# Mixture-of-experts stages: alternating last down products, one-hot matrix from the ranks, last two weight loads behind the stored rows

## The chip, the cores and the metric
The kernel runs on one core of one Trainium2 chip. The metric is the device time of one execution in microseconds. The parts that matter here are TensorE (PE, matrix products, with its weight loads shown as PEld), VectorE (DVE), ScalarE (ACT), GpSimd (POOL), SyncE (SP, which here only issues transfers) and the 16 DMA engines that they share.

## What is computed
Two transformer-like blocks run one after the other over 256 tokens (plus 256 context tokens in the second) of width 1024, all in fp32. The second block has two layers, and each ends in a routed mixture of 32 experts. That is the part that the change touches:

```python
g_idx  = argmax(h @ grp_w + grp_b)              # one of 4 groups
e_logit = (h @ exp_w + exp_b)[group g_idx]      # its 8 experts
top_v, top_i = top_k(e_logit, 2)
w = g_prob * softmax(top_v)                     # the two weights
# tokens sorted by expert, padded to blocks
y = (silu(x @ w_gate[e]) * (x @ w_up[e])) @ w_down[e]    # per block
out[token] += y * w
```

Layer 0 routes 512 tokens, layer 1 routes 256. Each expert has a gate and an up matrix of 1024x512 and a down matrix of 512x1024: three loads of 2 MB.

## The kernel before
**The order of a layer.** `route(l)` finds each token's two experts and their places. `experts(l)` runs over blocks of 64 rows, two blocks to a turn; there are 17 turns in layer 0 and 16 in layer 1 for these inputs. `combine(l)` gathers each token's two rows of results, weights them and adds them to the residual. Each engine has its own version of the three functions, and semaphores join them. Nothing is planned by a scheduler: each engine's order is the order of its code.

**Routing.** VectorE works on one small table `rt` in a chain of small operations, each waiting for its predecessor. It copies the logits from PSUM (L1580), finds the group, the two experts and the 0/1 matrix M of chosen experts (L1601). PE then counts the rank of each token within its expert with `before` and all-ones matrices (L703, one product for each pair of token tiles), and the number of tokens per expert (L709). After that PE runs 24 (layer 0) or 16 (layer 1) filler products (`keep_busy`, L580). VectorE meanwhile computes the two weights (L1604 to L1608), then the blocks and destinations (L1612 to L1635), then in `rows` (L1557, L1560) the one-hot matrix that picks the first turn's tokens, then the plan of blocks and experts that the other engines read from memory (L1645 to L1655) and `rows_to` (L1658 to L1661), the row addresses for scattering results (`y_to`). Then `experts` starts on VectorE.

**A turn.** PE multiplies the token rows with the one-hot matrix (`turn_tokens`, L724). VectorE copies the result (`tokens`, L1675, once per block). PE does gate and up of a block together (`up`, L737), ScalarE the silu (L1211), VectorE the product (`gated`, L1683). PE transposes it (`turn_hidden`, L747), VectorE copies that (L1689), and PE does the down product (`down`, L760). Its matmuls alternate between the left and right half of the columns of the array. In the first turn VectorE also has the late destinations to compute (L1696 to L1706), and at the head of each loop turn the next one-hot matrix (L1709, L1557, L1560), ahead of `gated`.

**The loads.** SP issues all weight loads into a ring of slots (L458), in an order written out by hand. A gate and up pair waits until the earlier `up` on its slot is done (`m_full`); a down load waits until the down product that last used its slot is done (`y_full`). At the end of a layer come gate and up of the last turn's second block, then its two down matrices. In layer 0 SP then waits for the last down product and issues the next layer's loads.

**The last turn.** PE does `turn_hidden` of block 0, `up` of block 1, `last_down(0)`, `turn_hidden` of block 1, the transposes of the weighted one-hot matrix (L809), `last_down(1)`. Here block s fills columns 64s to 64s+63 of the array, all of its matmuls in that half. The results of this turn stay on the chip. All earlier ones go to `y_rows` in memory: most by a scatter of GpSimd (L2014), the last few by ScalarE's stores (L1234). When the stores have landed, ScalarE raises `y_all` (L1251), and GpSimd starts the gathers (L2021), two for each of the 4 (layer 0) or 2 (layer 1) tiles of 128 tokens, 4 KB per token. VectorE weights them (L1737, L1738), and PE adds all up (L818, L824, opened by L834).

Of the kernel before, what the change touches and what calls it, by code (L numbers as in the profile page):

```python
# [22 lines left out]
P = 128  # L23
D = 1024
# [116 lines left out]
def build(nc, a):  # L141

    ctx = ExitStack()
    with ctx:
# [248 lines left out]
        def _(sp_):  # L393
# [55 lines left out]
            def moe(l):  # L449
# [69 lines left out]
                gate_up(tl, b0)  # L519
                down(tl, 0, a0)  # L520
# [21 lines left out]
        def _(pe):  # L542
# [130 lines left out]
            def route(l):  # L673
# [38 lines left out]
            def experts(l):  # L712
# [55 lines left out]
                keep_busy(24 - 8 * l)  # L768
# [21 lines left out]
                def last_down(s):  # L790

                    pe.wait_ge(r["landed"][3 * s + 2], 16 * tl + 16)
                    pe.wait_ge(r["m_act"], 2 * tl + 2)
                    pe.wait_ge(r["hT"], 2 * tl + (s + 1))
                    wd = mslot(3 * s + 2, MJ, D)
                    for f in range(MJ):
                        off = (f % 2) * P + (f // 2) * B
                        for n in range(2):
                            ins = pe.matmul(T[s * B:(s + 1) * B, 4 + n, :], hT[:, s, off:off + B],  # L799
                                            wd[:, f, n * 512:(n + 1) * 512], start=(f == 0), stop=(f == MJ - 1))  # L800
                    ins.then_inc(r["y_full"], 1)
# [9 lines left out]
                last_down(1)  # L811
# [314 lines left out]
        def _(act):  # L1126
# [59 lines left out]
            def route(l):  # L1186
# [8 lines left out]
                A(rt[:, 512:512 + 5 * tt], rt[:, 512:512 + 5 * tt], ACT.Exp).then_inc(r["gx"], 1)  # L1195

            def experts(l):
# [216 lines left out]
        def _(dve):  # L1414
# [148 lines left out]

            def route(l):
# [101 lines left out]
            def experts(l):  # L1666
                t0 = first_turn(dve, l)
                dve.wait_ge(r["planned"], l + 1)
                tl = final_turn(dve, l, t0)

                def tokens(i, s):

                    if s == 0:
                        dve.wait_ge(r["tr"], i + 1)
# [397 lines left out]
```

## Time and profile before

| | us |
|---|---|
| runs: median (lowest to highest) | 2310.65 (2310.13 to 2315.69) |
| profiled execution | 2310.76 |
| its span, first to last instruction | 2308.9 |
| PE busy | 2164.5 (94%) |
| VectorE busy | 861.7 (37%) |
| ScalarE busy | 360.1 (16%) |
| GpSimd busy | 78.4 (3%) |
| mean granted clock of TensorE | 0.984 of full |
| bytes moved by DMA | 628.44 MB, 272 GB/s over the span |

The page divides the span into 40 slices of 57.7 us; a digit is a busy share in tenths. The expert stages lie at about 1050 to 1562 us (layer 0) and 1805 to 2282 us (layer 1). The times in timelines are microseconds from the first instruction. PE's busy time counts matmuls that overlap once, and includes fillers.

### The profile page before, as it was taken

The page shows a single profiled execution, that of the slowest core. Times are in us where ns is not written, and L with a number is a line of the kernel's source. Part 1 is how long each engine was busy: PE and PEld are TensorE (multiplying, and loading weights), DVE is VectorE, ACT ScalarE, POOL GpSimd, SP SyncE. Part 2 cuts the span into 40 slices and gives each one's busy share as a digit, 9 for nine tenths or more (in the row PEclk, how much of TensorE's full clock was granted, in tenths as well). Part 3 has the DMA queues.
Part 4 walks back from the last instruction along what each step waited for, and adds up shares of the span by engine and source line. Part 5 has one row for each costly group of instructions (what it writes and reads, how often), then busy time and mean ns, then how long its engine had stood idle before and what let it go on. Part 6 is the DMA issues. An engine that isn't in the chain of part 4 may idle for free. (4 is left out here: it accounts for less than half of the span.)

```text
span 2308.9 us, 27509 instructions
## 1 busy us (share of the span) xinstructions
PE 2164.5 (94%) x10712; PEld 1342.4 (58%) x10712; DVE 861.7 (37%) x1822; ACT 360.1 (16%) x690; POOL 78.4 (3%) x83
## 2 busy tenths in 40 slices
PE   8999999979999999999999999999999998998896
PEld 7888887658888854545444444436557433333333
DVE  3466664043666659533111111123453411111112
ACT  3311112041111140330000000003122100000001
POOL 0000000000000010000000000010000000000000
PEclk9999999999999999999999999999999999999998
DMA  8557667411666683235999999995222699999994
GB/s 281 219 183 254 218 218 255 155 64 59 233 222 251 234 278 116 109 146 212 426 426 427 427 425 426 392 408 198 73 109 84 259 425 425 425 426 426 426 381 165
DMA packets 134545, 628.44 MB, mean 272 GB/s; under 512 B 8374, under 2 KB 13526, under 8 KB 100560
## 3 DMA queue, kind: packets, MB, share of 16 engines
q1 hardware_dynamic: 122112, 595.90, 65.0%
q0 software_dynamic: 10224, 27.19, 3.4%
q10 hardware_dynamic: 2144, 4.46, 0.5%
q8 instruction: 43, 0.70, 0.1%
q14 instruction: 22, 0.18, 0.0%
HBM read 606.41 MB, written 30.41 MB: 276 GB/s over the span
## 5 line engine op out<-in xcount | busy, mean ns | idle before, releaser
L737 PE MATMUL T<-ring,S 128*64 128x512 f32 x2112 | 489.2, 618 | 61.3 <-DMA ring<-in_exp_w_up 59.5
L737 PEld LDWEIGHTS T<-ring,S 128*64 128x64 f32 x2112 | 153.1, 141 | 350.4 <-issue 338.3
L621 PE MATMUL T<-X,ring 128*128 128x256 f32 x1536 | 337.6, 379 | 0.7 <-ACT X L1139 0.7
L621 PEld LDWEIGHTS T<-X,ring 128*128 128x128 f32 x1536 | 290.9, 190 | 40.7 <-issue 1.6
L1463 DVE SCALAR_TENSOR_TENSOR S<-ring,cs,S 128x512 f32<-128x512 f32 x336 | 229.7, 748 | 0.0
L760 PE MATMUL T<-ring,S 128*64 128x512 f32 x992 | 223.5, 592 | 0.0
L1683 DVE TENSOR_TENSOR S<-S,T 128x256 f32<-128x256 f32 x66 | 27.8, 421 | 458.9 <-ACT S L1211 458.9
L557 PE MATMUL T<-ring 128*128 128x256 f32 (+1 forms) x624 | 192.5, 468 | 2.4 <-ACT ring L1177 1.4
L724 PE MATMUL T<-S 128*128 128x128 f32 x1600 | 184.3, 275 | 1.7 <-DVE S L1560 1.7
L629 PE MATMUL T<-S,ring 128*128 128x256 f32 x768 | 176.1, 382 | 10.2 <-DVE S L1491 10.2
L724 PEld LDWEIGHTS T<-S 128*128 128x128 f32 x1600 | 181.2, 192 | 2.7 <-DVE S L1560 1.5
L629 PEld LDWEIGHTS T<-S,ring 128*128 128x128 f32 x768 | 143.9, 190 | 43.6 <-DVE S L1491 25.0
L557 PEld LDWEIGHTS T<-ring 128*128 128x128 f32 x624 | 117.6, 190 | 75.9 <-issue 60.4
L760 PEld LDWEIGHTS T<-ring,S 128*64 128x64 f32 x992 | 72.1, 137 | 140.8 <-issue 140.8
L1211 ACT ACTIVATE S<-T 128x256 f32<-128x256 f32 x66 | 25.4, 384 | 728.0 <-PE T L737 728.0
L557 PE MATMUL T<-X,ring 128*128 128x256 f32 x512 | 112.8, 383 | 10.9 <-DMA X<-in_xT 10.6
L557 PEld LDWEIGHTS T<-X,ring 128*128 128x128 f32 x512 | 98.1, 192 | 25.3 <-DMA X<-in_xT 10.6
L1477 DVE SCALAR_TENSOR_TENSOR S<-T,vec,S 128x255 f32<-128x255 f32 x192 | 79.3, 476 | 70.6 <-ACT S L1151 70.6
L1675 DVE COPY S<-T 128x512 f32<-128x512 f32 x66 | 45.2, 688 | 160.2 <-PE T L724 160.2
L1151 ACT ACTIVATE S<-T,vec 128x256 f32<-128x256 f32 x96 | 49.0, 560 | 316.7 <-PE T L621 316.7
L2014 POOL DMA_INDIRECT y_rows<-S,rows_to x56 | 55.6, 992 | 1255.4 <-ACTq L1221 1219.7
L1689 DVE COPY S<-T 128x256 f32<-128x256 f32 x66 | 28.1, 425 | 178.5 <-PE T L747 172.1
(298 smaller groups left out, 1604.5 us busy)
## 6 DMA issues: line engine op xcount, KB each, us to landing
ring<-in_exp_w_gate SPq DMA_DIRECT2D x66, 2048.0 KB, 15.8
ring<-in_exp_w_up SPq DMA_DIRECT2D x66, 2048.0 KB, 24.1
ring<-in_exp_w_down SPq DMA_DIRECT2D x66, 2048.0 KB, 22.5
ring<-in_ffn_w_up SPq DMA_DIRECT2D x24, 2048.0 KB, 12.7
ring<-in_mod_w SPq DMA_DIRECT2D x24, 2048.0 KB, 7.9
ring<-in_ffn_w_down SPq DMA_DIRECT2D x12, 2048.0 KB, 7.9
y_rows<-zb POOLq DMA_DIRECT2D x4, 3072.0 KB, 27.0
ring<-in_kv_w SPq DMA_DIRECT2D x4, 2048.0 KB, 13.1
```

The lines of the kernel that those rows point to most:

```text
L557: ins = pe.matmul(bank(u + m // per)[:, (m % per) * width:(m % per + 1) * width], w[:, k, (m0 + m) * P:(m0 + m + 1) * P], rhs(k), start=(k ...
L621: ins = pe.matmul(T[:, m % 2, h * S:(h + 1) * S], w[:, k, m * P:(m + 1) * P], x1[:, k, :], start=(k == 0), stop=(k == KT - 1))
L629: ins = pe.matmul(T[:, 4 + d // 2, (d % 2) * S:(d % 2 + 1) * S], wd[:, m, d * P:(d + 1) * P], gT[:, m % 2, :], start=False, stop=False, sk ...
L724: ins = pe.matmul(T[:, 6 + k // 4, (k % 4) * P:(k % 4 + 1) * P], hrow[:, t, k * P:(k + 1) * P], onehot[:, t, :], start=(t == 0), stop=(t = ...
L737: ins = pe.matmul(T[c * B:(c + 1) * B, s, :].rearrange("p (g n) -> p g n", g=2), xgT[:, k, s * B:(s + 1) * B], w[:, :, k * CH + c * 256:k ...
L760: ins = pe.matmul(T[n * B:(n + 1) * B, 4 + s, :], hT[:, s, off:off + B], wd[:, f, n * 512:(n + 1) * 512], start=(f == 0), stop=(f == MJ - 1))
L1151: A(hab[:, m % 2, h, :], T[:, m % 2, h * S:(h + 1) * S], ACT_F, scale=vec[:, ds(i * 8 + (VEC["ffn_conv_w"] + cw), 1)], bias=vec[:, ds(i * ...
L1463: ins = STT(out=macc[:, j, v, :], in0=w, scalar=sc, in1=macc[:, j, v, :], op0=ALU.mult, op1=ALU.add)
L1477: return STT(out=hab[:, b, h, shift:S], in0=T[:, b, h * S:(h + 1) * S - shift], scalar=vec[:, ds(i * 8 + (VEC["ffn_conv_w"] + cw), 1)], in ...
L1675: V.tensor_copy(xgT[:, :, s * B:(s + 1) * B], T[:, 6:8, :].rearrange("p a (k n) -> p (a k) n", k=4)[:, :, s * B:(s + 1) * B])\
L1689: V.tensor_copy(hT[:, s, :], T[:, 2, 0:256]).then_inc(r["hT"], 1)
L2014: pool.indirect_dma_start(y_halves, bass.IndirectOffsetOnAxis(ap=rows_to[:, b:b + 1], axis=0), yb[:, b % 2, :], None, bounds_check=2 * B * ...
```

## The change
1. `experts` on SP: a wait for `y_all` ahead of the last turn's two down loads, in both layers.
2. `route` on PE: the ranks come from one product with `before` over all token tiles and one product with all ones for each distance between tiles, 4 in place of 10 products in layer 0 and 2 in place of 3 in layer 1.
3. `experts` on PE: the fillers ahead of the first `turn_tokens` are gone; ten fillers stand ahead of the last `up`. The transposes for the weights and `turn_hidden` of block 1 come before both last downs. Of these, two matmuls of block 0 come first, behind a wait for its weights; then, behind a wait for the weights of block 1, the matmuls of the two blocks alternate.
4. `route` on VectorE: no copy of the logits, the group is read from PSUM. The first one-hot matrix is made right after the ranks, from the first 64 ranks of the two first experts, in two operations. The token copies of the first turn move from `experts` into `route`: in layer 0 behind the plan, in layer 1 ahead of it. The five operations for the weights move behind both. The table for ScalarE's exponential moves to columns 992 on.
5. `experts` on ScalarE: the copy of the transposed weights comes before the last turn's results.

```diff
@@ SP, experts
                 gate_up(tl, b0)
+                sp_.wait_ge(r["y_all"], l + 1)
                 down(tl, 0, a0)
                 down(tl, 1, b0)
@@ PE, route
-                for t in range(tt):
-                    for s in range(t + 1):
-                        ins = pe.matmul(bank(u)[:, t * NE:(t + 1) * NE], tabv("before", P) if s == t else ones,
-                                        m_[:, s, :], start=(s == 0), stop=(s == t))
+                pe.matmul(bank(u)[:, 0:tt * NE], tabv("before", P), rt[:, 0:tt * NE], start=True, stop=False,
+                          skip_group_check=True)
+                for d in range(1, tt):
+                    ins = pe.matmul(bank(u)[:, d * NE:tt * NE], ones, rt[:, 0:(tt - d) * NE], start=False,
+                                    stop=(d == tt - 1), skip_group_check=True)
@@ PE, experts
-                keep_busy(24 - 8 * l)
...
                 turn_hidden(tl, 0)
+                keep_busy(10, 3)
                 up(tl, 1, 3, second, tl + 1)
-                last_down(0)
-                turn_hidden(tl, 1)
                 pe.wait_ge(r["gw"], l + 1)
                 for t in range(TT[l]):
                     ins = pe.transpose(T[:, 3, t * P:(t + 1) * P], onehot[:, t, :], ident)
                 ins.then_inc(r["gw_full"], 1)
-                last_down(1)
+                turn_hidden(tl, 1)
+                pe.wait_ge(r["landed"][2], 16 * tl + 16)
+                pe.wait_ge(r["m_act"], 2 * tl + 2)
+                pe.wait_ge(r["hT"], 2 * tl + 1)
+                order = [(f, n) for f in range(MJ) for n in range(2)]
+                for f, n in order[0:2]:
+                    last_down(0, f, n)
+                pe.wait_ge(r["landed"][5], 16 * tl + 16)
+                pe.wait_ge(r["hT"], 2 * tl + 2)
+                for j in range(8):
+                    if j + 2 < 8:
+                        last_down(0, *order[j + 2])
+                    last_down(1, *order[j])
@@ ACT, experts
                 gate(tl, 1)
+                act.wait_ge(r["gw_full"], l + 1)
+                A(gwT[:, 0:TT[l] * P], T[:, 3, 0:TT[l] * P], ACT.Copy).then_inc(r["gw_out"], 1)
                 act.wait_ge(r["y_full"], 2 * tl + 3)
...
-                act.wait_ge(r["gw_full"], l + 1)
-                A(gwT[:, 0:TT[l] * P], T[:, 3, 0:TT[l] * P], ACT.Copy).then_inc(r["gw_out"], 1)
@@ DVE, route
-                ins = V.tensor_copy(lg, bank(u, tt * 36).rearrange("p (t e) -> p t e", t=tt))
-                ins.then_inc(free[u % 4], 1)
-                read(dve, u)
-                G, E = lg[:, :, 0:4], lg[:, :, 4:36]
+                lgp = bank(u, tt * 36).rearrange("p (t e) -> p t e", t=tt)
+                G, E = lgp[:, :, 0:4], lg[:, :, 4:36]
...
-                dve.wait_ge(r["gx"], l + 1)
-                own(V.tensor_reduce(gp, ge, AX.X, ALU.add))
...
+                u = u0[f"rank{l}"]
+                got(dve, u)
+                t0 = first_turn(dve, l) if l else 0
+                slot1 = rt[:, 704:704 + 2 * tt].rearrange("p (t e) -> p t e", t=tt)
+                STT(out=slot1, in0=bank(u, n).rearrange("p (t e) -> p t e", t=tt)[:, :, 0:2], scalar=1.0,
+                    in1=M[:, :, 0:2], op0=ALU.add, op1=ALU.mult).then_inc(r["oh_own"], 4)
+                dve.wait_ge(r["oh_own"], t0 * 5 + (4 - l))
+                V.tensor_tensor(onehot[:, 0:tt, :].rearrange("p t (e j) -> p t e j", e=2),
+                                tab[:, TAB["iota"] + 1:TAB["iota"] + 1 + B].unsqueeze(1).unsqueeze(1)
+                                .to_broadcast([P, tt, 2, B]),
+                                slot1.unsqueeze(3).to_broadcast([P, tt, 2, B]), ALU.is_equal).then_inc(r["oh"], 1)
...
-                rows(l, first_turn(dve, l) if l else None, -l)
+                if l == 1:
+                    tokens(t0, 0)
+                    tokens(t0, 1)
...
                 V.tensor_copy(plan[0:1, l, 0:nb_ + 1], fl).then_inc(r["planned"], 1)
+                if l == 0:
+                    tokens(t0, 0)
+                    tokens(t0, 1)
+                dve.wait_ge(r["gx"], l + 1)
+                own(V.tensor_reduce(gp, ge, AX.X, ALU.add))
...
@@ DVE, experts
-                tokens(t0, 0)
-                tokens(t0, 1)
```

## Rows read from the trace of the kernel before

**Rows 1.** The page: DMA's busy tenths by slice; the costliest group.

```profile
DMA  8557667411666683235999999995222699999994
...
L737 PE MATMUL T<-ring,S 128*64 128x512 f32 x2112 | 489.2, 618 | 61.3 <-DMA ring<-in_exp_w_up 59.5
```

**Rows 2.** Timeline, layer 0's routing: start, us, engine, line, operation, [idle before, releaser].

```profile
1027.73 0.31 DVE L1580 COPY rt<-T 128x144 f32<-128x144 f32 x1 [4.02 <-PE T L686]
...
1033.76 2.42 PE L703 MATMUL T<-rt,tab 128*128 128x32 f32 x20 [0.70 <-DVE rt L1601]
...
1037.18 0.19 DVE L1612 COPY rt<-T 128x32 f32<-128x32 f32 x1 [2.14 <-PE T L709]
...
1044.13 0.35 DVE L1560 SCALAR_TENSOR_TENSOR S<-tab,rt,S 128x128 f32<-128x128 f32 x1
...
1044.62 7.38 PE L724 MATMUL T<-S 128*128 128x128 f32 x64 [0.68 <-DVE S L1560]
...
1052.05 1.29 DVE L1675 COPY S<-T 128x512 f32<-128x512 f32 x2 [4.18 <-PE T L724]
1052.88 7.09 PE L737 MATMUL T<-ring,S 128*64 128x512 f32 x32 [0.88 <-DVE S L1675]
...
1060.49 0.42 DVE L1683 TENSOR_TENSOR S<-S,T 128x256 f32<-128x256 f32 x1 [1.65 <-ACT S L1211]
```

**Rows 3.** Timeline of layer 1's routing, the same columns.

```profile
1796.97 0.85 PE L703 MATMUL T<-rt,tab 128*128 128x32 f32 x6 [1.46 <-DVE rt L1601]
...
1803.12 0.29 DVE L1557 TENSOR_SCALAR S<-tab,rt 128x128 f32<-128x128 f32 x1 [0.70 <-DVE rt L1635]
...
1804.43 3.84 PE L724 MATMUL T<-S 128*128 128x128 f32 x32 [1.02 <-DVE S L1560]
...
1807.03 0.18 DVE L1661 CAST rows_to<-rt 128x28 int32<-128x28 f32 x1
1808.38 1.29 DVE L1675 COPY S<-T 128x512 f32<-128x512 f32 x2 [1.18 <-PE T L724]
...
1813.77 0.35 DVE L1560 SCALAR_TENSOR_TENSOR S<-tab,rt,S 128x128 f32<-128x128 f32 x1
...
1816.68 0.42 DVE L1683 TENSOR_TENSOR S<-S,T 128x256 f32<-128x256 f32 x1 [2.56 <-ACT S L1211]
```

**Rows 4.** Windows: stretch, us, busy of PE PEld DVE ACT POOL, clock, DMA, GB/s.

```profile
1038.00:1038.50 0.50, 0.50 (x3) 0.18 (x2) 0.47 (x2) 0.00 (x0) 0.00 (x0) 0.50 0.24 98
```

**Rows 5.** Timeline, the end of layer 0's experts.

```profile
1538.23 8.78 PE L737 MATMUL T<-ring,S 128*64 128x512 f32 x32 [3.56 <-DMA ring<-in_exp_w_up]
...
1544.10 1.00 POOL L2021 DMA_INDIRECT ring<-y_rows,dst  x1 [64.84 <-ACTq L1251]
...
1561.83 0.39 PE L834 MATMUL T<-zb 128*128 128x512 bf16 x1
```

**Rows 6.** Timeline, the end of layer 1's experts.

```profile
2253.87 1.13 ACTq L1234 DMA_DIRECT2D y_rows<-S  x2
...
2257.81 9.59 PE L737 MATMUL T<-ring,S 128*64 128x512 f32 x32 [4.46 <-DMA ring<-in_exp_w_up]
...
2263.11 0.98 POOL L2021 DMA_INDIRECT ring<-y_rows,dst  x1 [33.45 <-ACTq L1251]
...
2275.23 7.05 PE L799 MATMUL T<-ring,S 128*64 128x512 f32 x16 [0.39 <-DVE S L1689]
```

**Rows 7.** The chain that ended last, a down product: start, us, what.

```profile
2223.70 3.43 PE T L760 x16
```

**Rows 8.** DMA issues to an idle queue, size, us to landing: second of two; lone.

```profile
ring<-in_exp_w_up SPq DMA_DIRECT2D x1, 2048.0 KB, 13.1
...
ring<-in_exp_w_gate SPq DMA_DIRECT2D x1, 2048.0 KB, 7.7
```

**Rows 9.** DMA queues from 1539 to 1540 us: packets, MB, share of 16 engines.

```profile
q1 hardware_dynamic: 44, 0.36, 85.2%
q10 hardware_dynamic: 41, 0.08, 21.7%
```

More of the change, by code:

```diff
@@ L789, in experts, with last_down @@
                     turn(t0 + q, 0, even, q - (PAIRS - 2))
[L790 to L801, printed above, removed]
+                def last_down(s, f, n):
+                    ins = pe.matmul(T[s * B:(s + 1) * B, 4 + n, :], hT[:, s, (f % 2) * P + (f // 2) * B:][:, 0:B],
+                                    mslot(3 * s + 2, MJ, D)[:, f, n * 512:(n + 1) * 512],
+                                    start=(f == 0), stop=(f == MJ - 1))
+                    if f == MJ - 1 and n == 1:
+                        ins.then_inc(r["y_full"], 1)
                 turn_hidden(tl, 0)
+                keep_busy(10, 3)
                 up(tl, 1, 3, second, tl + 1)
-                last_down(0)
-                turn_hidden(tl, 1)
                 pe.wait_ge(r["gw"], l + 1)
@@ L1194, in route @@
                 act.wait_ge(r["ge"], l + 1)
-                A(rt[:, 512:512 + 5 * tt], rt[:, 512:512 + 5 * tt], ACT.Exp).then_inc(r["gx"], 1)
+                A(rt[:, 992:992 + 5 * tt], rt[:, 992:992 + 5 * tt], ACT.Exp).then_inc(r["gx"], 1)
             def experts(l):
@@ L1562, in rows, with tokens @@
                 ins.then_inc(r["oh"], 1)
+            def tokens(i, s):
+                if s == 0:
+                    dve.wait_ge(r["tr"], i + 1)
+                V.tensor_copy(xgT[:, :, s * B:(s + 1) * B],
+                              T[:, 6:8, :].rearrange("p a (k n) -> p (a k) n", k=4)[:, :, s * B:(s + 1) * B])\
+                    .then_inc(r["xT"], 1)
             def route(l):
@@ L1570, in route @@
                 M, oh1, oh2, tmp = v3(0, NE), v3(128, NE), v3(256, NE), v3(384, NE)
-                ge, gap = v3(512, 4), v3(512 + 4 * tt, 1)
+                ge, gap = v3(992, 4), v3(992 + 4 * tt, 1)
                 lg, t4, ohg = v3(544, 36), v3(688, 4), v3(704, 4)
@@ L1590, in route @@
                 own(V.tensor_scalar(ohg, ohg, -1.0, 1e30, ALU.add, ALU.mult))
-                E4 = E.rearrange("p t (g e) -> p t g e", g=4)
-                own(V.tensor_tensor(E4, E4, ohg.unsqueeze(3).to_broadcast([P, tt, 4, 8]), ALU.add))
+                groups = lambda v: v.rearrange("p t (g e) -> p t g e", g=4)
+                own(V.tensor_tensor(groups(E), groups(lgp[:, :, 4:36]), ohg.unsqueeze(3).to_broadcast([P, tt, 4, 8]), ALU.add))
+                V.tensor_tensor(ge, G, bc(gm, 4), ALU.subtract).then_inc(free[u % 4], 1)
+                read(dve, u)
                 for m_, i_, oh in ((m1, i1, oh1), (m2_, i1, oh2)):
@@ L1602, in route @@
                 V.tensor_tensor(gap, m2_, m1, ALU.subtract).then_inc(r["ge"], 1)
-                dve.wait_ge(r["gx"], l + 1)
-                own(V.tensor_reduce(gp, ge, AX.X, ALU.add))
-                own(V.tensor_scalar(w1, gap, 1.0, None, ALU.add))
-                own(V.tensor_tensor(w1, w1, gp, ALU.mult))
-                own(V.reciprocal(w1, w1))
-                own(V.tensor_tensor(w2, w1, gap, ALU.mult))
+                u = u0[f"rank{l}"]
[9 more added lines that the diff above has]
+                                slot1.unsqueeze(3).to_broadcast([P, tt, 2, B]), ALU.is_equal).then_inc(r["oh"], 1)
                 u = u0[f"rank{l}"]
@@ L1655, in route @@
                 V.tensor_copy(plan[0:1, l, 0:nb_ + 1], fl).then_inc(r["planned"], 1)
+                if l == 0:
[3 more added lines that the diff above has]
+                own(V.tensor_reduce(gp, ge, AX.X, ALU.add))
+                own(V.tensor_scalar(w1, gap, 1.0, None, ALU.add))
+                own(V.tensor_tensor(w1, w1, gp, ALU.mult))
+                own(V.reciprocal(w1, w1))
+                own(V.tensor_tensor(w2, w1, gap, ALU.mult))
                 n, io, to = 4 * PAIRS, TAB["iota"], rt[:, 936:936 + 4 * PAIRS]
```

7 lines of the change are left out of this document (removed).

## The prediction, made before the changed kernel was run
> **What bounds the kernel now.** I read the page's slices first: in both expert stages, slices 18 to 26 and 31 to 39, the DMA engines are at nine tenths or more [rows 1]. The group of the experts' up projections says the same from the other side: its idle time is spent waiting for the up weights [rows 1]. So each expert stage is a stream of 2 MB loads. Its length follows from the bytes, and a change can move only three things: when the stream starts (the routing ahead of it), gaps in it, and what follows its last byte. That is also all that this change touches. The timeline of the two routings [rows 2, 3] shows when the first turn's work begins, and the timeline of the two stage ends [rows 5, 6] what follows the last load.
>
> The profiled execution took 2310.76 us (span 2308.9, 1.9 us around it); the median of the runs is 2310.65, the same within 0.1 us. All sums are made against 2310.76. A measurement of this kernel can tell about 0.3% (6.9 us) from no change, so the bounds are 2303.8 and 2317.7.
>
> **Routing, layer 0** [rows 2]. Now the rank matmuls L703 start at 1033.76, and the one-hot matrix is ready when the last L1560 ends at 1044.48: the whole rank and destination chain of VectorE lies between. The change makes the matrix straight from the ranks.
> - The copy L1580 goes: -0.31, with its gap -0.34. L1585 moves by seven places but stays ahead of M, and costs nothing either way. Reading PSUM in place of SBUF I bound at 0 to 0.3 for four small operations, and take 0. M is ready at 1033.4.
> - Rank matmuls: 20 instructions in 2.42 us are 0.12 each. Now four matmuls, 8 instructions: 1.0. Ranks at 1034.4.
> - VectorE: one small operation (0.2 with its semaphore) and one of 128x512; the nearest row is L1675, two such in 1.29, so 0.65 to 0.7. The matrix is ready at 1035.5, 9.0 us earlier.
> - The 24 filler matmuls go. In the trace they cover a stretch in which the granted clock falls to 0.50, the lower of the two levels, 1.2 GHz, after the gap ahead of L703 [rows 4]; it lasts 3.4 us. The gap ahead of L703 stays, so I take it that the low stretch comes again and now lies over the token matmuls L724: 7.38 becomes 9.1 (half of 3.4 is lost). If it doesn't come, 1.7 less. They end at 1044.7.
> - VectorE meanwhile does the destinations (from L1612 at 1037.18 to 1044.48 is 7.3, less 2.4 of one-hot operations: 4.9) and the plan (plan and y_to together are 2.8 in layer 1 [rows 3], here on twice the blocks some 3.5, of which y_to 0.9: 2.6), from 1035.6 to 1043.1: hidden under L724. The copies L1675 run at 1044.8 to 1046.1, and L737 starts at 1045.6 in place of 1052.88, so 7.3 earlier.
> - The next step does not follow in full. Behind the two copies VectorE still has in order: five weight operations (about 0.2 each, 1.0), y_to (0.9), registers (0.5), and the late destinations with the first loop's one-hots (4.5 in layer 1 [rows 3], and some 1.0 more for two more tiles: 5.5). That is 7.9 to 8.1, so L1683 can start at 1054.2 to 1054.4; its input is there at 1053.1 (L737 end plus 0.4 for ScalarE). Before, VectorE had done all this while it waited for PE. L1683 moves from 1060.49 to 1054.4: **-6.1**, and not -7.3.
>
> L1683 counts because the token matmuls, the second up and so the loads of gate and up behind it follow from it; from there the DMA engines are full.
>
> **Routing, layer 1** [rows 3]. M -0.25. Ranks: 4 instructions, 0.5, at 1797.3. The register load of first_turn now stands between the ranks and the matrix; the idle time ahead of L1557 shows 0.7 for it. Small operation and matrix of 128x256: 0.7. PE starts tokens at 1799.0 in place of 1804.43; 3.84 becomes 5.5 with the low clock, end 1804.4. Copies to 1805.7. Then plan and y_to (from 1804.37, where the last one-hot ends just ahead of L724, to 1807.21: 2.85), weights 1.0, registers 0.8, late destinations and one-hots (1809.67 to 1814.12: 4.5): VectorE is free at 1815.0. Up ends at 1812.3, its input is ready at 1812.7: it is VectorE that is late now, by 2.3. L1683 moves from 1816.68 to 1815.0: **-1.7**. At the full clock it would be -3.3 (and -7.7 in layer 0). The first two loads of the stream leave 4 us earlier, but then the queue runs dry until the second up is done, so they give nothing more.
>
> **Stage ends** [rows 5, 6]. Now the last two down loads queue behind the last gate and up loads and land while PE does that up. PE then does two last_down of 7.05 each, all in one column group. Alternated, two column groups overlap as in L760, where 16 instructions take 3.43 [rows 7]; that is 0.43 a matmul in pairs against 0.88 alone. If both weights lay ready, the two would take 8.7 in place of 14.1.
> - But SP now waits for y_all ahead of both downs. Nothing else is queued behind it in layer 1; in layer 0 the loads of the next layer, which wait for the last down anyway. Who waits is PE. y_all I put 0.9 before the first gather [rows 5, 6], GpSimd's own start: 1543.2 and 2262.2.
> - With no down load in the queue, the stores share with nobody once the up weights are through. In layer 1 they are issued from 2253.87 to 2255.04 [rows 6] and land at y_all, 7.2 after the last issue. I bound the gain from 0 (the latency is their own) to 4.5 (a lone 2 MB load lands after 7.7 [rows 8], of which 5 are its bytes at 0.42 MB per us, so 2.7 may do), and take 3.2, some two thirds: y_all at 1540.0 and 2259.0.
> - The downs are issued 0.4 and 0.85 after y_all into an idle queue. The second of two 2 MB loads sent together into an idle queue landed 13.1 after its issue [rows 8]. So alone it would land at y_all+14.
> - The gathers leave at the same moment. Where two queues were both full, they moved nearly the same number of packets, 44 and 41 [rows 9]; the weights' are of 8 KB (0.36 MB by 44), a gathered row is 4 KB. So the gathers get a third: 2.1 of 4.2 MB, which at 0.41 MB per us costs the loads 5.1. The bounds are 0 (loads first) and 10 in layer 0, 5 in layer 1 (equal bytes). The second down lands at y_all+19.1: 1559.1 and 2278.1.
> - PE then has 14 of the 16 matmuls left: 6 pairs 5.15, two alone 1.76, together 6.9. It has stood idle some 6 us. After 4.46 idle the up took 9.59 against 7.09 [rows 2, 6], so I add 2.5 (0 if the clock holds, and no row gives a gain). With 0.1 for the semaphore PE is done at 1568.6 and 2287.6, before at 1561.83 and 2282.28 [rows 5, 6]: **+6.8** and **+5.3**.
> - The ten fillers ahead of the last up (2.1 us) lie in its 4.46 of waiting. The one-hot transposes and their ScalarE copy move ahead of the downs: nothing, PE and ScalarE wait there. The combination's first half waits for four gathers and VectorE's work on them. Four gathers are 2.1 MB, so they land by y_all+19 as well, and VectorE is done some 4 later, under PE's y_all+28.6.
>
> Of arbitration the Trainium skill says, in "DMA: Bandwidth & Descriptors", section "Queues, rings and completion order", that each DMA engine goes round its queues packet by packet. The trace's 44 against 41 agrees, and it speaks against this change: loads held back until the gathers start get no precedence over them. Were the queues served in order of issue, the second down would land 5 us sooner and the sum would be 10 lower.
>
> **Sum.** 2310.76 - 6.1 - 1.7 + 6.8 + 5.3 = **2315.1**.
>
> **Rivals.**
> 1. *The clock holds* (fewer or later low stretches): starts -11.0, ends +4.3 and +2.8: 2306.9. For: the gap ahead of L703 gets 0.3 shorter. Against: after the 4.46 of idle in layer 1 and the stall ahead of layer 0's last up both ups were slow, 9.59 and 8.78 [rows 5, 6]. Half of it (one site of each) gives 2311. Chance 0.24.
> 2. *The loads come first* and the gathers wait: ends +1.7 and +0.2, so 2304.9, and with the clock 2296.7. For: the downs are issued half a microsecond ahead of the first gather. Against: the packet counts. Chance 0.12.
> 3. *Slower: the stores land no sooner.* Their 8 us from the first issue to y_all are their own latency, SP holds the downs for all of it, and each stage end is 3.2 later: 2321.5. It decides for slower from a y_all that is less than 1.9 us earlier than now, with the rest as forecast. For: a lone 2 MB load has 2.7 us of its own besides its bytes, and a store may have more; against: the 0.08 MB that they moved in a microsecond beside the loads' 0.36 [rows 9] says that they were slowed. Chance 0.18.
> 4. *The alternation does not overlap* (the two go to different banks, where L760's go to one): 14 matmuls at 0.88 are 12.3, 5.4 more each: 2326. Against: L737 and L760 overlap whatever their banks. Chance 0.04.
> 5. *VectorE does not hold the first turn*, as one of its orders is shorter than I add up: up to 1.2 and 2.3 less, 2311.6. Chance 0.07.
>
> The forecast keeps 0.35, and with errors of 3 us around it about a fifth of it lies above 2317.7. Faster: most of rival 2 and a little of 1, 0.14. Slower: rivals 3 and 4 and that fifth, 0.29. Same: 0.57. The range reaches from rival 2's upper case to rival 3: 2303.5 to 2322.
>
> **What would show it.** Token matmuls at about 1035.6 and 1799, 9 and 5.4 earlier than now; L1683 right behind a VectorE operation and not behind ScalarE; the two down loads issued at y_all, a hole of some 3 us in the DMA share ahead of them, and PE idle for 5 to 9 us in the last downs, released by in_exp_w_down. The prediction is wrong if the downs land less than 16 us after y_all, or if the low clock does not meet the token matmuls.

## The result, and the profile after

The changed kernel takes 2309.18 us (median), the kernel before, on the same chip, 2312.97: a ratio of 0.9983, 95% interval 0.9976 to 0.9990, so 0.17% or 3.9 us less. That is within 0.3%. (One execution of each kernel took far longer, 3208.1 and 4559.0 us, and is left out of the ratio.) The forecast was 2315.1, 4.3 us more than before. Two large things nearly cancel in this change, and the forecast had the gain too small and the loss too large, so its sign is the wrong one.

The page of the changed kernel, DMA by slice and the up group [rows 1]:

```profile
DMA  8557667411667683236999999985222699999993
L740 PE MATMUL T<-ring,S 128*64 128x512 f32 x2112 | 482.9, 611 | 58.0 <-DMA ring<-in_exp_w_up 56.4
```

Both expert stages are still streams of loads. The profiled execution (2311.07 us, span 2309.3) is no shorter than that of before (2310.76): its part ahead of the experts, which the change doesn't touch, ran 3.46 us later (ScalarE's copy of the logits, L1193, which comes before TensorE transposes them, starts at 1030.07; the same copy, L1183, at 1026.61 before). So each layer is measured from that copy of its own (it is not the VectorE copy L1580 that the change removes), which starts at 1788.99 in layer 1 (before: 1791.14). Timeline, layer 0's first turn:

```profile
1039.10 7.38 PE L727 MATMUL T<-S 128*128 128x128 f32 x64 [0.25 <-DVE S L1628]
1046.52 1.29 DVE L1578 COPY S<-T 128x512 f32<-128x512 f32 x2
1047.36 7.09 PE L740 MATMUL T<-ring,S 128*64 128x512 f32 x32 [0.88 <-DVE S L1578]
...
1054.55 0.38 ACT L1221 ACTIVATE S<-T 128x256 f32<-128x256 f32 x1 [16.10 <-PE T L740]
...
1055.68 0.35 DVE L1570 SCALAR_TENSOR_TENSOR S<-tab,rt,S 128x128 f32<-128x128 f32 x1
1055.94 0.41 DVE L1709 TENSOR_TENSOR S<-S,T 128x256 f32<-128x256 f32 x1
```

Against [rows 2] and the copy, the token matmuls L727 start 9.0 us earlier (9.03 behind it instead of 18.01), at full clock (7.38 long), and the first gated product L1709 comes 8.0 earlier (25.87 instead of 33.88). It stands right behind VectorE's L1570; ScalarE had been done 1.0 before. Layer 1:

```profile
1796.53 5.47 PE L727 MATMUL T<-S 128*128 128x128 f32 x32 [0.92 <-DVE S L1628]
...
1802.78 7.09 PE L740 MATMUL T<-ring,S 128*64 128x512 f32 x32 [0.78 <-DVE S L1578]
...
1809.91 0.38 ACT L1221 ACTIVATE S<-T 128x256 f32<-128x256 f32 x1 [13.82 <-PE T L740]
...
1812.42 0.35 DVE L1570 SCALAR_TENSOR_TENSOR S<-tab,rt,S 128x128 f32<-128x128 f32 x1
1812.69 0.41 DVE L1709 TENSOR_TENSOR S<-S,T 128x256 f32<-128x256 f32 x1
1813.44 5.39 PE L727 MATMUL T<-S 128*128 128x128 f32 x32
```

Here the gated product is 1.8 earlier (23.70 behind the copy, before 25.54 [rows 3]), and VectorE holds it by 2.4. But the second turn's token run is 5.39 long, where it took 3.76 before: TensorE had stood idle for 3.30 us between up and that run, and the granted clock was at the lower level again, as this window shows (columns: stretch, us, busy of PE, PEld, DVE, ACT, POOL, clock, DMA share, GB/s):

```profile
1814.00:1816.00 2.00, 2.00 (x12) 2.00 (x11) 0.06 (x1) 0.00 (x0) 0.00 (x0) 0.52 1.02 434
```

That eats most of the gain. Layer 0's end:

```profile
1528.91 1.23 ACTq L1244 DMA_DIRECT2D y_rows<-S  x2
...
1532.17 7.09 PE L740 MATMUL T<-ring,S 128*64 128x512 f32 x32 [1.63 <-DMA ring<-in_exp_w_up]
...
1532.80 0.90 SPq L458 DMA_DIRECT2D ring<-in_exp_w_down  x2
...
1533.48 1.00 POOL L2045 DMA_INDIRECT ring<-y_rows,dst  x1 [60.52 <-ACTq L1261]
...
1541.51 1.93 PE L796 MATMUL T<-ring,S 128*64 128x512 f32 x4 [0.88 <-DMA ring<-in_exp_w_down]
...
1548.91 9.94 PE L796 MATMUL T<-ring,S 128*64 128x512 f32 x28 [5.47 <-DMA ring<-in_exp_w_down]
```

Layer 1's end:

```profile
2255.93 7.09 PE L740 MATMUL T<-ring,S 128*64 128x512 f32 x32 [2.85 <-DMA ring<-in_exp_w_up]
...
2256.64 0.90 SPq L458 DMA_DIRECT2D ring<-in_exp_w_down  x2
...
2272.75 9.83 PE L796 MATMUL T<-ring,S 128*64 128x512 f32 x28 [5.45 <-DMA ring<-in_exp_w_down]
```

In both, SyncE issues the two last down loads only 0.6 and 0.7 us after the up weights have landed, the second lands 16.1 after that, TensorE stands idle for 5.5, and the 28 matmul instructions left (two for each of the 14 matmuls of the code) take 9.9 and 9.8 where the clock at full gives 7.1 (e1, below). The windows of the two ends (same columns) show the hole:

```profile
1529.00:1535.00 6.00, 4.37 (x22) 1.58 (x21) 3.42 (x12) 0.00 (x0) 1.21 (x2) 1.00 0.42 104
1535.00:1540.00 5.00, 4.84 (x24) 1.61 (x20) 0.29 (x1) 0.51 (x2) 3.78 (x5) 1.00 0.98 407
2254.00:2259.00 5.00, 3.07 (x16) 1.11 (x18) 0.00 (x0) 0.00 (x0) 1.48 (x2) 1.00 0.40 100
```

In a kernel whose expert stages are streams of loads, the DMA engines lose the equivalent of 3.5 us (6.00 by 0.58) in layer 0 and 3.0 (5.00 by 0.60) in layer 1.

### The profile page after: what moved, and what is told of

It is laid out like the page before. It is cut to its first block and busy times, and to the rows that moved or that the text cites. A ratio compares the mean times of both kernels' runs of the same rounds, so it can differ in the third digit from the quotient of the medians.

```text
span 2309.3 us, 27430 instructions
## 1 busy us (share of the span) xinstructions
PE 2154.5 (93%) x10678; PEld 1341.6 (58%) x10678; DVE 859.4 (37%) x1812; ACT 360.2 (16%) x690; POOL 78.5 (3%) x83
## 5 line engine op out<-in xcount | busy, mean ns | idle before, releaser
L1709 DVE TENSOR_TENSOR S<-S,T 128x256 f32<-128x256 f32 x66 | 27.8, 421 | 450.3 <-ACT S L1221 450.3
L727 PE MATMUL T<-S 128*128 128x128 f32 x1600 | 187.5, 278 | 1.2 <-DVE S L1628 1.2
L727 PEld LDWEIGHTS T<-S 128*128 128x128 f32 x1600 | 184.5, 195 | 1.4 <-DVE S L1628 1.0
L558 PE MATMUL T<-X,ring 128*128 128x256 f32 x512 | 113.8, 385 | 10.5 <-DMA X<-in_xT 10.2
L558 PEld LDWEIGHTS T<-X,ring 128*128 128x128 f32 x512 | 98.9, 194 | 25.2 <-DMA X<-in_xT 10.2
```

The source lines that it names most:

```text
L558: ins = pe.matmul(bank(u + m // per)[:, (m % per) * width:(m % per + 1) * width], w[:, k, (m0 + m) * P:(m0 + m + 1) * P], rhs(k), start=(k ...
L727: ins = pe.matmul(T[:, 6 + k // 4, (k % 4) * P:(k % 4 + 1) * P], hrow[:, t, k * P:(k + 1) * P], onehot[:, t, :], start=(t == 0), stop=(t = ...
```

## The experiments

Each run is read by four stretches, in us: from the logits' copy to the start of the last up, which waits for its landed weights (*start*), and from there to the 16 matmuls of the layer norm behind the combination (*end*), for each layer. The first line gives the kernel before, the others the difference to it; the last two columns are the ratio of the times to before, with its interval, and what it makes of 2312 us.

```
kernel                        start 0  end 0  start 1  end 1    sum   ratio (95%)               us
before                         511.62  40.31   466.67  33.66
changed                          -9.5   +3.0     +0.3   +2.2   -4.1   0.9983 (0.9976-0.9990)   -3.9
e1 no wait                       -8.4   -5.1     +0.8   -6.4  -19.1   0.9932 (0.9919-0.9946)  -15.7
e2 routing alone                -10.2   -1.7     -0.8   +0.1  -12.6   0.9967 (0.9955-0.9979)   -7.6
e3 end alone                     -0.5   +4.3     +0.1   +2.3   +6.2   1.0020 (1.0011-1.0029)   +4.6
e8 fillers in the last downs     -9.6   +3.3     +0.5   +2.5   -3.4   0.9976 (0.9966-0.9985)   -5.5
e9 wait for the second only      -9.1   -3.6     -0.8   -4.9  -18.4   0.9922 (0.9908-0.9936)  -18.0
e5 fillers at the start          -9.6   +1.5     -0.5   +2.3   -6.3   0.9975 (0.9965-0.9984)   -5.8
e4 weight operations late       -10.6   +1.9     -3.0   +2.1   -9.6   0.9972 (0.9961-0.9984)   -6.5
e6 gathers last                  -9.3   +6.0     +0.7   +5.3   +2.7   1.0009 (1.0000-1.0019)   +2.1
e7 e1, e4 and fillers            -9.0   -6.0     -4.0   -6.5  -25.5   0.9900 (0.9885-0.9916)  -23.1
e10 e9, e4 and fillers          -10.7   -1.4     -3.0   -4.8  -19.9   0.9918 (0.9905-0.9930)  -19.0
e11 e2 and end fillers           -9.5   -1.7     -3.8   -2.5  -17.4   0.9938 (0.9924-0.9953)  -14.3
e12 e7, downs in series         -10.4   -1.7     -3.0   -2.5  -17.6   0.9936 (0.9922-0.9950)  -14.8
```

The sums of stretches and the times agree to 5 us. Runs with the same code differ as well. Layer 0's start varies by 1.7 us and its end by up to 2.2 (e9, e10). Layer 1's end varies by 0.3 at most. Layer 1's start lies 0.8 above to 0.8 below before in six of the seven runs that leave the changed routing and its first turn as they are, and at -3.8 in the seventh, e11.

**The parts against each other: e1, e2, e3.** The theory after the two traces: the routing gives 8 or more us, the wait of SyncE takes most of it back. The rival: the wait pays for itself, and the start's gain is lost inside the turns.

e1:

```diff
-                sp_.wait_ge(r["y_all"], l + 1)
```

> The changed kernel without SyncE's wait for the stored rows ahead of the last two down loads; all else as changed. Theory A (the wait only holds the weights back): the last two downs are issued right behind the last up, about 9 us earlier than the 2256.64 of layer 1, and land before or at the up's end; the rows' stores take about 8.0 us again beside the full queue (3.7 with the wait), so the gathers start some 4 us later, but the end of the last downs moves forward by 8 or more in each layer and the kernel ends 8 to 16 us earlier than the changed one, about 2293 to 2301. Theory B (the wait pays for itself, as the change supposes: the weights' packets and the late gathers cost the combination what the downs gain): the combination ends at the same time or later, and the kernel is within 2 us of the changed one or slower.

Measured: 0.9932, a median of 2295.2 us, as theory A has it. The ends are 8.1 and 8.6 us shorter than the changed kernel's, both below before. Timeline and windows of e1 in layers 1 and 0:

```profile
2248.07 7.09 PE L739 MATMUL T<-ring,S 128*64 128x512 f32 x32 [3.06 <-DMA ring<-in_exp_w_up]
...
2256.46 1.93 PE L795 MATMUL T<-ring,S 128*64 128x512 f32 x4
2259.05 7.09 PE L795 MATMUL T<-ring,S 128*64 128x512 f32 x28 [0.66 <-DMA ring<-in_exp_w_down]
```

```profile
1530.00:1535.00 5.00, 4.06 (x20) 1.34 (x20) 2.67 (x9) 0.00 (x0) 0.00 (x0) 1.00 0.99 412
```

The second weight lands 11 us behind the up weights instead of 16.8, TensorE waits 0.66, the clock holds, and the DMA engines have no hole. The rows' stores are slow again: layer 0's are issued at 1529.08 and the first gather leaves at 1537.85, 8.8 later, where the changed kernel needs 4.6. So the wait does speed up the stores; it costs 8 us an end all the same.

e2 is the changed kernel with the end of before:

```diff
-                sp_.wait_ge(r["y_all"], l + 1)
-                keep_busy(10, 3)
...
-                for j in range(8):
-                    if j + 2 < 8:
-                        last_down(0, *order[j + 2])
-                    last_down(1, *order[j])
+                last_down(0)
+                turn_hidden(tl, 1)
...
+                last_down(1)
```

> The changed routing alone (rank products, first one-hot matrix from the ranks, first turn's token copies earlier, weights of the combination behind them), with the end of each layer as in the kernel before. Theory A (the gain is made at layer 0's start and nowhere else): 8.0 us less than before at layer 0's first gated product, of which all comes through to the end of layer 0; nothing at layer 1, where the second token run meets the half clock: about 2304 to 2306 where the kernel before has 2313, and 3 to 5 us faster than the changed kernel. Theory B (the time gained at the start is given back inside layer 0's turns, and what moved the end was the alternation): within 3 us of before.

Measured: 0.9967, 7.6 us less than before and 3.7 less than the changed kernel: theory A. By the stretches it is layer 0's start (-10.2), and 1.7 at layer 0's end, whose code is that of before but whose last up met the full clock (7.09, before 8.78). Layer 1 gains 0.7, less than starts vary.

e3 is the kernel before with the same lines put in and none of the routing's.

> The kernel before with the changed end of each layer alone: the last two downs issued when the rows have landed, their matmuls alternating, their fillers, and ScalarE's transposed one-hot copy first. Theory A (the end costs what the two traces give from the up's landing to the end of layer 0, 26.6 against 23.6 us, and 2.4 in layer 1): 5 to 6 us slower than before, about 2318. Theory B (the end costs nothing, and the routing's gain is lost elsewhere): within 2 us of before.

Measured: 1.0020, 4.6 us more, by its trace +4.3 and +2.3 at the ends: near theory A. -7.6 and +4.6 make -3.0, beside the -3.9 measured, so no effect of the two halves on each other can be seen.

**Is it the clock or the landing: e8, e9.** The wait's 8 us could be the 2.8 that the last downs lose at the lower clock, and the rest. e8 puts fillers into the idle time:

```diff
+                keep_busy(18, 6)
                 pe.wait_ge(r["landed"][5], 16 * tl + 16)
```

> The changed kernel, wait for the rows kept, with 18 filler matmuls on TensorE between the first pair of the last downs and the wait for the second weight. The wait costs 7.2 us at the combination of layer 0 and 8.0 of layer 1 (changed kernel against the same without the wait). Theory A: 2.5 of each are the clock: the last downs ran 9.94 and 9.83 us at 0.50 after 5.47 and 5.45 us of idle time, where 7.09 is the time at full clock; with the fillers they run at full clock in about 7.1 to 7.4, and the kernel ends about 5 us before the changed one, still some 7 to 8 behind the one without the wait. Theory B: the matmuls' length is set by the weights' arrival or by writes into the ring, not by the clock: they run 9.8 again and nothing is gained.

```profile
2263.87 4.06 PE L581 MATMUL T<-zb 128*128 128x512 bf16 x18
2270.87 8.78 PE L796 MATMUL T<-ring,S 128*64 128x512 f32 x28 [2.94 <-DMA ring<-in_exp_w_down]
```

```profile
2271.00:2272.00 1.00, 1.00 (x4) 0.66 0.05 20
2272.00:2274.00 2.00, 2.00 (x8) 0.50 0.00 0
2274.00:2276.00 2.00, 2.00 (x10) 0.82 0.00 0
2276.00:2278.00 2.00, 2.00 (x11) 1.00 0.00 0
```

Both theories miss (the windows' columns here are stretch, us, PE, clock, DMA share, GB/s). The downs ran 8.78 with the clock at 0.50 for part of it, so it is the clock and the fillers helped, but 2.94 us without a filler were left and the lower level came for some 3.5 us all the same. And in both layers the weight landed 17.1 after its issue instead of 15.6 (the second of the pair is issued 0.5 behind the first). Why it did isn't known. The ends are as long as the changed kernel's, and the ratio can't be told from it.

e9 moves the wait between the two loads:

```diff
-                sp_.wait_ge(r["y_all"], l + 1)
                 down(tl, 0, a0)
+                sp_.wait_ge(r["y_all"], l + 1)
                 down(tl, 1, b0)
```

> The changed kernel with SyncE's wait between the two last down loads: the first is issued right behind the last up, the second when the stored rows have landed. Theory A (what costs is the second load's late start, and the two loads' sharing of the queue): the second lands about 13 us after its issue instead of 15.6, the rows' stores land 1 to 4 us later than with an empty queue, so 0 to 3 us better than the changed kernel, and 10 or more behind the one without a wait. Theory B (the first load was what the gathers and stores had to be spared from): no better than the changed kernel, or slower.

Measured: 0.9922, as good as e1. Both theories miss by 10 us or more, and this is the most instructive miss of the set: I had put the price on the second load, whose start is as late as in the changed kernel.

```profile
1532.74 0.38 SPq L458 DMA_DIRECT2D ring<-in_exp_w_down  x1
...
1541.56 7.09 PE L796 MATMUL T<-ring,S 128*64 128x512 f32 x28 [0.92 <-DMA ring<-in_exp_w_down]
```

Issued alone, with the DMA engines at 0.06 in the 0.7 us before, it lands after 8.8, little more than half the time that it takes as the second of two beside the gathers, 15.6. The 2 MB of the first load have gone through before, in time that the changed kernel leaves empty. In the ends, where starts don't enter, e9 is 1.5 us longer than e1 in each layer and 6.7 and 7.1 shorter than the changed kernel. (In layer 0 its last up also ran at the lower clock, 8.78 instead of 7.09, which the edit doesn't touch.) So of the 8.1 and 8.6 us that the wait costs, some 7 are the first load's.

**What the gathers take: e6.** GpSimd waits with its gathers until both weights have landed (TensorE says so).

```diff
                 pe.wait_ge(r["landed"][5], 16 * tl + 16)
+                pe.sem_inc(r["dn"], 1)
...
                 pool.wait_ge(r["y_all"], l + 1)
+                pool.wait_ge(r["dn"], l + 1)
```

> The changed kernel with GpSimd's gathers held until both last down weights have landed. It measures what the gathers take from the loads. Theory A (they share the engines packet for packet): the second down lands 13 us after its issue instead of 15.6, the last downs end 2.6 us earlier, but the gathers then start some 11 us later and the combination, which needs them, ends 2 to 6 us later in layer 0 and about even in layer 1: slower than the changed kernel by 2 to 6 us. Theory B (the loads' 15.6 us are the restart of an empty queue and not the gathers): the second down lands 15 or more after its issue again, and the kernel is slower by 5 to 10 us.

```profile
1533.59 0.90 SPq L458 DMA_DIRECT2D ring<-in_exp_w_down  x2
```

```profile
1546.12 7.09 PE L796 MATMUL T<-ring,S 128*64 128x512 f32 x28 [2.84 <-DMA ring<-in_exp_w_down]
...
1553.70 0.75 DVE L1762 TENSOR_SCALAR ring<-ring,rt 128x1024 f32<-128x1024 f32 x1 [11.82 <-DMA ring<-y_rows,dst]
...
1560.16 1.91 PE L829 MATMUL T<-tab,ring 128*128 128x128 f32 x8 [6.95 <-issue]
```

The pair lands 12.5 after the first issue instead of 16.1: the gathers cost the loads 3.6 us, 1 more than expected. The weights' gain is lost behind them, where TensorE now stands idle for 6.95: VectorE has waited 11.82 for gathered rows and weights them only now. The kernel is 6 us slower than the changed one. Theory A holds, at the upper end of its range.

**The starts: e5, e4.** e5 adds, ahead of the first turn loop on TensorE,

```diff
+                keep_busy(6 + 6 * l)
```

> The changed kernel with fillers on TensorE behind the first turn's first up, ahead of the first turn loop (6 in layer 0, 12 in layer 1), to cover the time in which VectorE isn't ready for the first gated product. Theory A (layer 1 gained nothing at its start because the 3.30 us of idle time put the second token run at the half clock, 5.39 us instead of 3.76): that run takes 3.8, layer 1's last up starts 1.5 to 2 us earlier relative to its logits, layer 0 is unchanged; 1.5 to 2 us faster than the changed kernel, which only the trace can tell apart from nothing. Theory B (the next gate load's arrival sets the turn): the token run is shorter, but the last up starts at the same time.

```profile
1807.51 2.76 PE L581 MATMUL T<-zb 128*128 128x512 bf16 x12
...
1811.16 3.76 PE L727 MATMUL T<-S 128*128 128x128 f32 x32
```

The token run takes 3.76, as theory A has it. The last up of layer 1 starts only 0.8 us earlier than in the changed kernel, half of what was expected and no more than starts vary, so theories A and B aren't told apart.

e4 moves the weight operations of VectorE:

```diff
                 gated(tl, 0)
                 hidden(tl, 0)
+                dve.wait_ge(r["gx"], l + 1)
+                own(V.tensor_reduce(gp, ge, AX.X, ALU.add))
...
+                own(V.tensor_tensor(w2, w1, gap, ALU.mult))
```

> The changed kernel with VectorE's five small weight operations moved from ahead of the first gated product to behind the first turn's first hidden copy. Theory A (VectorE holds the first turn: its last operation ahead of the gated product ends 1.0 us after ScalarE's result in layer 0 and 2.4 after it in layer 1): the first gated product comes 1.0 us earlier relative to the logits in layer 0 (24.3 instead of 25.3) and up to 2.4 earlier in layer 1 (21 instead of 23.3), and both reach the layer's end: 2 to 3.5 us faster than the changed kernel, with 1.6 on top if the idle time of 3.30 us shrinks enough to spare the half clock. Theory B (the hold is 1.0 in both, as the operations are 1.0 us long): 2 us.

The first gated product stands 24.9 behind the logits' copy in layer 0 (25.9 in the changed kernel) and 22.7 in layer 1 (23.7): 1.0 in both, as theory B has it (the expectation counts from the copy's end, 0.6 and 0.4 later). But the second token run of layer 1 then took 3.76, and layer 1's last up starts 3.3 earlier. The ratio is 0.9972. So one microsecond less of idle time came with a token run that is 1.6 shorter. The last up's 3.3 is more than both together; the four runs with this edit (e4, e7, e10, e12) all start it 3.0 to 4.0 earlier than before, but so does e11 without it, and e5 with the short token run alone doesn't.

**Put together: e7, e10.** e7 is e1 with the edit of e4 and `keep_busy(2 + 6 * l)` ahead of the first turn loop; e10 is e9 with the same two.

> The changed kernel with three edits: no wait for the rows ahead of the last downs, the five small weight operations of VectorE moved behind the first turn's first hidden copy, and fillers on TensorE ahead of the first turn (2 in layer 0, 8 in layer 1). Theory A (the wait costs, VectorE holds the first turn by 1.0 us in layer 0 and 2.4 in layer 1, and layer 1's second token run meets the half clock after 3.30 us of idle time): 1.0 more than the run without the wait alone in layer 0 and up to 2.8 in layer 1, so 2 to 4 us faster than that run. Theory B (what is late next takes it up: the gate's weights or the loads' order): equal to the run without the wait within 1 us.

> The changed kernel with the wait for the rows between the two last down loads, VectorE's weight operations behind the first turn's hidden copy, and fillers ahead of the first turn (2 in layer 0, 8 in layer 1). Theory A (the edits add up: the wait between the loads was worth what no wait is, a ratio to before of 0.992, and the other two gave 5.0 us at layer 1's combination and 1.3 at layer 0's in the run without the wait): 5 to 8 us under the run with the wait between the loads alone, a ratio to before of 0.989 to 0.990, equal to the run with all three edits and no wait. Theory B (the wait between the loads frees the gathers, which ended last in layer 0 in the run without the wait): 1 to 3 us better than that run, ratio 0.988 or 0.989.

e7 is the fastest, 0.9900, 23 us less than before. Its advantage over e1 is 7 to 8 us by the times and 6.4 by the stretches, more than theory A's 2 to 4: layer 1's last up starts 4.8 us earlier, and both token runs are at full clock. The edits account for the second of them only. The first comes ahead of them; it took 3.84 here and 5.47 in e4, e10 and e12, which have the same code up to there, so 1.6 us may be luck. e10 is at 0.9918, better than e9 by less than can be told and short of its forecast. Its ends are 4.5 and 1.7 longer than e7's: in layer 0 TensorE waited 3.13 us for the second weight and then ran 8.78.

```profile
1545.06 8.78 PE L797 MATMUL T<-ring,S 128*64 128x512 f32 x28 [3.13 <-DMA ring<-in_exp_w_down]
```

With a wait between the loads the end can hang on an idle stretch, 0.92 to 3.13 us long in e9 and e10; in e1 it was 0.66 in layer 1 and none in layer 0.

**Alternation or fillers: e11, e12.** e11 is e2 with `keep_busy(10, 3)` ahead of the last up; e12 is e7 with the last downs in series and in their old order, so the transposes and ScalarE's copy are back behind them too.

> The run with the changed routing alone, plus the ten fillers ahead of the last up; no alternation, no wait, no moved transposes. It tells the fillers from the alternation, which came together in the run without the wait (ratio to before 0.9932 against 0.9967 for the routing alone). Theory A (in layer 1 the fillers spare the last up the half clock, 9.64 us against 7.09, and the alternation gives the other half): about 2.5 us under the routing alone, ratio 0.9955, with the alternation's share the other 2.3 at layer 1 and 0.3 at layer 0. Theory B (the fillers do nothing, the alternation all): ratio 0.9967. Theory C (the fillers do it all): 0.993.

> The run with all three edits and no wait (ratio to before 0.9900), with the last downs one after the other as in the kernel before: it prices the alternation by itself, with no clock loss and no hold at the starts. Theory A (once both weights are there at the up's end, the alternating pairs save TensorE's time: from the last up's start to the modulation product behind the combination the run with all three took 34.3 us in layer 0 and 27.2 in layer 1, the run with routing and fillers alone 38.6 and 31.2): 8 us slower than with the alternation, ratio 0.9935. Theory B (the alternation brings nothing, since the routing with the fillers alone was at 0.9938 and the changed kernel without the wait at 0.9932): ratio 0.990 to 0.991.

e11: 0.9938, between theories A and C. The fillers shorten layer 1's end by 2.6 (the up takes 7.09 instead of 9.64), as in A; another 2.9 stand in layer 1's start, which they don't touch, and aren't explained by them. That left the alternation in doubt, and e12 settles it: 0.9936 against 0.9900, and the ends of e12 are 4.3 and 4.0 longer. TensorE's own time agrees: two times 7.04 in series (below) against the 9.05 that 32 alternating instructions took in layer 0 of e1.

```profile
2245.87 7.09 PE L739 MATMUL T<-ring,S 128*64 128x512 f32 x32 [2.78 <-DMA ring<-in_exp_w_up]
2252.78 7.03 PE L803 MATMUL T<-ring,S 128*64 128x512 f32 x16
...
2260.79 7.05 PE L803 MATMUL T<-ring,S 128*64 128x512 f32 x16 [0.39 <-DVE S L1704]
```

## Why the prediction was wrong

By the terms of its sum, forecast against measured in the two profiles:

| term | forecast | measured |
| --- | --- | --- |
| layer 0's start | -6.1 | -8.0 at the first gated product, -9.5 at the last up |
| layer 1's start | -1.7 | -1.8 at the first gated product, +0.3 at the last up |
| layer 0's end | +6.8 | +3.0 (+3.1 up to the end of the last downs) |
| layer 1's end | +5.3 | +2.2 (+2.2) |
| sum | +4.3 | -4.1 |

Of the 8.4 us between the two sums, the ends give 6.9 and layer 0's start 3.4; layer 1's start takes 2.0 back.

- **Layer 0's start: the step that failed is "the gap ahead of L703 stays".** It went. The copy that freed the logits' PSUM bank had come first; its release now comes later, with L1608, and the row transposes on TensorE wait for it:

```profile
1032.99 2.40 PE L694 MATMUL T<-tab,ring 128*128 128x128 f32 x20 [0.38 <-DVE rt L1608]
1035.23 1.89 PE L581 MATMUL T<-zb 128*128 128x512 bf16 x8
1036.95 0.41 PE L703 MATMUL T<-rt,tab 128*128 128x128 f32 x2
```

 TensorE's own work ends later and runs up to the rank matmuls without a gap, and no low stretch follows: the token matmuls, forecast at 9.1, took 7.38 in the changed kernel and in every run that keeps its routing. The prediction had this as rival 1, with about the right price (-7.7 for the start). That the closed gap is what keeps the clock up is argued from the traces; no run put the gap back. For it speaks layer 1 of the same kernel, where 0.70 us were left ahead of L703 and the token run took 5.47; against a firm rule, that run took 3.84 in e2, e7, e9 and e11 with 0.70 or 0.71 there.
- Another 1.5 us of layer 0 come between the first turn and the last up. The starts of the runs with this routing lie from 501.0 to 503.2, all 8.4 or more below before, so it isn't one profile's chance; what gives it stays open.
- **Layer 1's start: right at the gated product, for the reasons given** (VectorE holds it, the low clock meets the first token run). Where the clock held in that run (e2, e9, e11), the product came 22.2 behind the copy, 3.3 earlier than before, as the prediction has it for that case. The step "L1683 counts" failed: what counted was the idle time that this hold makes, and the second token run behind it, 1.6 us longer. e5 and e4 bring it back to 3.76, and in e7, with both, the last up starts 4.3 us earlier than in the changed kernel. How the rest of the 4.3 comes about stays open.
- **The ends: right mechanism, two terms mis-sized.** First the stores: y_all was forecast 1.8 and 1.2 us after the up weights' landing; it came 0.4 after it in both layers, by the prediction's own 0.9 ahead of the first gather. The queue freed of loads gives the stores more than the 3.2 taken, and rival 3 has it the wrong way round: the first gather leaves 4.6 and 5.8 after the first store's issue where it took 8.9 and 9.2 before. Second the loads beside the gathers: 19.1 from y_all forecast, 16.3 and 16.4 measured (16.1 from the first load's issue). The gathers took 3.6 (e6) and not 5.1, and a pair by itself lands 12.5 after the first issue and not 13.6.
- Why not 5.1: the queues do share packet for packet, as forecast. Between 1544 and 1545 (queue, packets, MB, share):

```profile
q1 hardware_dynamic: 35, 0.29, 67.9%
q0 software_dynamic: 35, 0.14, 35.1%
```

 But from 1533 to 1549 the gathers moved 1.84 MB beside the weights' 4.19, not the 2.1 that the forecast took. At its 0.41 MB per us that is 0.6 of the 1.5 us. Their data begins late: the first gather is issued at 1533.48, and its queue moves nothing before 1538. Where the other 0.9 went isn't shown. The Trainium skill's statement on arbitration, in "DMA: Bandwidth & Descriptors", section "Queues, rings and completion order", that each engine goes round the queues packet by packet, holds in these rows, 35 packets against 35; the prediction let it act from the first packet on.
- The clock at the ends was right: +2.5 forecast, 2.85 and 2.74 measured. The alternation was right too: the 28 instructions at full clock take 7.09 in e1, 6.9 was forecast, and rival 4 is out. (Its premise was off too: in the code both matmuls of a pair have the same n and go to the same bank, as in L760.) What the prediction didn't price is the same change without the wait. It says what the alternation gives if both weights lie ready (8.7 in place of 14.1) and not that they nearly do once the wait is gone. The wait costs 8.1 and 8.6 us, 16.7 together, the largest number of this case.

The prediction named two things that would make it wrong: downs that land less than 16 us after y_all, and a low clock that misses the token matmuls. The first stayed just out (16.3 and 16.4), the second came in layer 0.

## What to carry to other kernels

In a stage that is a stream of loads, a load that is held for something other than its own buffer can leave a hole in the stream. Here a wait that sped the stores up by some 4 us cost 8 in each layer, and moving it by one load gave 7 of them back. The Trainium skill says, in "DMA: Bandwidth & Descriptors", section "Rules for kernel authors", to issue a transfer early and wait for it late; e1 and e9 agree, with ends 6.7 to 8.6 us shorter than the changed kernel's. And before an engine is made to wait, look at what its idle time does to the next long run of matmuls: in three places of the changed kernel 3.3 to 5.5 us of idle were followed by the lower clock (5.39 instead of 3.76, 9.94 and 9.83 instead of 7.09), so fillers or one short operation less can be worth more than their own length. But the length of the idle stretch doesn't decide alone: e7's last up, with ten fillers ahead of the wait, ran at full clock after 3.34.

```profile
2239.97 7.09 PE L739 MATMUL T<-ring,S 128*64 128x512 f32 x32 [3.34 <-DMA ring<-in_exp_w_up]
```

## What the runs showed of the hardware

- A 2 MB load issued alone into the emptied queue landed after 8.8 us beside starting gathers (e9); the second of two after 12.0 without gathers (e6), 15.6 with them (changed kernel), 17.1 in e8.
- Layer 0's last two row stores landed 2.8 us after their issue (median) where the loads were nearly through (changed kernel), and 6.7 beside a full queue (e1).
- The last downs met the lower clock after 2.94 us of idle time as after 5.45, but lost less to it: 8.78 and 9.83 for 7.09 of work (e8 and the changed kernel, layer 1). After 2.84 and 3.11 in e6 they kept the full clock, 7.09.
- Two fp32 down products of 64 columns each, to different partition halves of PSUM (in pairs to the same bank, the next pair to the other), overlap: 28 instructions in 7.09 us (e1), 0.25 each by count, against 16 in 7.03, 0.44 each, in series (e12).
